# The gMLP gate of a two-layer encoder step: bias and value-norm offset moved from TensorE and GpSimd into a table

## The diff under test

For the prompt's blocks the bias products and both GpSimd passes go. Since W_s (n g + o) + b = g (W_s n) + (W_s o + b), with n the normalised value, g the gain and o the offset, the second term depends on the layer alone. It is made once for each layer (`constant`: a GpSimd cast of the offset to bf16, one bias product and four weight products, a ScalarE copy to `ctab`). VectorE's normalisation now writes bf16 itself. The gate of two blocks shares one full bank; the products of all four blocks come in down slot 5 (16 products, two banks). VectorE then makes, for each bank, two passes in place over PSUM (128 x 256 each: times gain, plus table) and one multiplication with `u` over 512 columns, in slots 5 and 6. The sample's gate keeps its bias product and its GpSimd work. The tile of gain and offset now lies in the rotary table's tile, loaded only in stages 0 and 2.

```diff
--- before.py
+++ after.py
@@ -32,7 +32,7 @@
 LEND = 28
 BACK = 2 * NFT
 
-C_GMIX, C_GFFN, C_CONV, C_FCW, C_PSC, C_SINK = 0, 8, 16, 22, 22 + 132, 22 + 132 + 2
+C_GMIX, C_GFFN, C_CONV, C_FCW, C_PSC, C_LNG = 0, 8, 16, 22, 22 + 132, 22 + 132 + 2
 C_LAYER = 22 + 132 + 4
 C_INVW = 2 * C_LAYER
 C_RC = C_INVW + 2
@@ -96,6 +96,7 @@
         fw = inp["ffn_conv_w"][l]
         colt[:, o + C_FCW:o + C_FCW + 132] = fw.reshape(3, 44, 128).transpose(2, 1, 0).reshape(128, 132)
         colt[:, o + C_PSC:o + C_PSC + 2] = inp["pool_scale"][l].reshape(2, 128).T
+        colt[:, o + C_LNG:o + C_LNG + 2] = inp["gmlp_ln_g"][l].reshape(2, 128).T
         sk = inp["attn_sink"][l]
         for h in range(4):
             hh, x = h // 2, h % 2
@@ -201,6 +202,7 @@
         self.qw = 32 if sm else 64
         self.eos = [0] if sm else [0, 1]
         self.pooled = m["pooled"][2] if sm else m["pooled"]
+        self.ng = 1 if sm else 2
 
     def windows(self, qb):
         if self.sm:
@@ -242,7 +244,7 @@
         return None
 
     setup = fin_sq = fin_sum = fin_rs = fin_y = fin_store = x_load = state_mix = state_ffn = state_save = norm_sq = norm_sum = norm_rs = norm_hn = tables = piece
-    norm_acc = proj_q = proj_k = conv_h = conv_c = conv_b = proj_u = gelu_u = value = value_rs = value_ln = gate = pool_in = pool_mean = pool_out = piece
+    norm_acc = proj_q = proj_k = conv_h = conv_c = conv_b = proj_u = gelu_u = value = value_rs = value_ln = constant = gate = gated = pool_in = pool_mean = pool_out = piece
     scores = exps = softmax = turn = attend = back = history = out = up = up_tail = halo = down_first = down = piece
     opening_stores = first_tiles = m_load = f_load = f_store = m_store = end = piece
 
@@ -315,6 +317,7 @@
         self.conv(samp, 1)
         self.state_save("c", samp)
         self.value_rs(main)
+        self.constant(main)
         self.pool_in(main, 0)
         self.attend(main, 0)
         self.scores(main, 2)
@@ -349,9 +352,9 @@
         self.pool_out(main, 1)
         self.gate(main, 0)
         self.gate(main, 1)
+        self.gated(main, 0)
         self.back(main, 3)
-        self.gate(main, 2)
-        self.gate(main, 3)
+        self.gated(main, 1)
         self.history(main)
         self.opening_stores()
         self.value(samp, 0)
@@ -381,6 +384,7 @@
         self.norm_sq(main, "F", 2)
         self.norm_sum(main, "F", 1)
         self.gate(samp, 0)
+        self.gated(samp, 0)
         self.out(main, 6)
         self.out(main, 7)
         self.norm_sq(main, "F", 3)
@@ -612,6 +616,8 @@
             if not both:
                 self.m_load(s, 10)
         if d == 2:
+            if cast(main.i):
+                self.constant(main)
             self.value_ln(main, 0)
             self.value_ln(main, 1)
         if d == 3:
@@ -655,6 +661,7 @@
         if d == 9:
             if both:
                 self.gate(mp[1], 0)
+                self.gated(mp[1], 0)
                 self.pool_out(mp[1], 1)
                 self.back(mp[1], 0)
                 self.out(mp[1], 0)
@@ -839,22 +846,45 @@
             ins = e.matmul(b[0:nt, 0:384], lhsT=h, rhs=w, start=k == 0, stop=k == 7)
         ins.then_inc(*s.pe_mix.inc("V", *p.id, tb))
 
-    def gate(self, p, tb):
-        e, s, m, nt, l = self.e, self.s, self.m, p.nt, p.l
-        b = self.bank("m", ("G",) + p.id + (tb,), s.dve_mix.at("G", *p.id, tb))
-        if p.i == 0 and p.x == 0 and tb == 0:
+    def constant(self, p):
+
+        e, s, m, l = self.e, self.s, self.m, p.l
+        b = self.bank("m", ("CT", l), s.act_mix.at("CT", l))
+        if l == 0:
             e.wait_ge(*s.ld_cast.at("bsr"))
             e.wait_ge(*s.dve_mix.at("wq"))
+        e.wait_ge(*s.pool_mix.at("lnb", l))
+        self.mix_tokens(p, b, m["lnbb"], 128).then_inc(*s.pe_mix.inc("CT", l))
+
+    def mix_tokens(self, p, b, v, nt):
+
+        e, m, l = self.e, self.m, p.l
         bv = b[:].rearrange("p (g t) -> p g t", g=4)
         bb = m["bsr"][:, l * 256:(l + 1) * 256].rearrange("p (g t) -> p g t", g=2)
         e.matmul(bv[:, 0:2, 0:nt], lhsT=m["bsr"][:, DEPTH * 256:DEPTH * 256 + 128], rhs=bb[:, :, 0:nt], start=True, stop=False)
-        e.wait_ge(*s.pool_mix.at("vln", *p.id, tb))
-        v = self.c.vln(p, tb)
         for g in range(4):
             gp, gq = g // 2, g % 2
             wo = (l * 4 + g) * 128
             ins = e.matmul(bv[gq * 64:(gq + 1) * 64, gp, 0:nt], lhsT=v[0:nt, g * 64:(g + 1) * 64], rhs=m["wmT"][0:nt, wo:wo + nt], start=False, stop=g >= 2)
-        ins.then_inc(*s.pe_mix.inc("G", *p.id, tb))
+        return ins
+
+    def gate(self, p, z):
+        e, s, m, l = self.e, self.s, self.m, p.l
+        b = self.bank("m", ("G",) + p.id + (z,), s.dve_mix.at("G", *p.id, z))
+        if p.sm:
+            e.wait_ge(*s.pool_mix.at("vln", *p.id, 0))
+            self.mix_tokens(p, b, self.c.vln(p, 0), p.nt).then_inc(*s.pe_mix.inc("G", *p.id, z))
+            return
+        bv = b[:].rearrange("p (z g t) -> p z g t", z=2, g=2)
+        for y in range(2):
+            tb = 2 * z + y
+            e.wait_ge(*s.dve_mix.at("ln", *p.id, tb))
+            v = self.c.vln(p, tb)
+            for g in range(4):
+                gp, gq = g // 2, g % 2
+                wo = (l * 4 + g) * 128
+                ins = e.matmul(bv[gq * 64:(gq + 1) * 64, y, gp, :], lhsT=v[:, g * 64:(g + 1) * 64], rhs=m["wmT"][:, wo:wo + 128], start=True, stop=True)
+        ins.then_inc(*s.pe_mix.inc("G", *p.id, z))
 
     def pool_in(self, p, hf):
         self.proj(p, "P%d" % hf, 14 + hf, self.s.act_mix.at("P", hf, *p.id))
@@ -939,7 +969,7 @@
         b = self.bank("m", ("wo",) + p.id + (c,), s.dve_x.at("wo", *p.id, c))
         for q, k in enumerate(KORDER):
             if c == 0 and k == 4:
-                e.wait_ge(*s.dve_mix.at("G", *p.id, p.nb - 1))
+                e.wait_ge(*s.dve_mix.at("G", *p.id, p.ng - 1))
             if c == 0 and k == 6:
                 e.wait_ge(*s.act_mix.at("W", 1, *p.id))
             if c == 0 and k == 0:
@@ -1108,7 +1138,7 @@
     def gelu_u(self, p):
         e, s = self.e, self.s
         if p.prev:
-            e.wait_ge(*s.dve_mix.at("G", *p.prev, p.nb - 1))
+            e.wait_ge(*s.dve_mix.at("G", *p.prev, p.ng - 1))
         for hf in range(2):
             e.wait_ge(*s.pe_mix.at("U%d" % hf, *p.id))
             self.act(p.ubuf[:, hf, 0:p.n], self.ps("U%d" % hf, *p.id)[:, 0:p.n], AF.Gelu_apprx_tanh).then_inc(*s.act_mix.inc("U", hf, *p.id))
@@ -1123,11 +1153,16 @@
                 e.wait_ge(*s.dve_mix.at("vhist", *p.same))
         gb = self.c.gv_before(p)
         if gb:
-            e.wait_ge(*s.pe_mix.at("G", *gb, 0 if gb[1] else 1 if p.x else 3))
+            e.wait_ge(*s.pe_mix.at("G", *gb, 0 if gb[1] else 1))
         if p.sm and p.prev:
             e.wait_ge(*s.st_gv.at(*p.prev))
         self.act(p.vt[0:nt, 1 + tb, :], b[0:nt, 0:128], AF.Copy).then_inc(*s.act_mix.inc("Vc", *p.id, tb))
         self.act(self.m["gv"][0:nt, tb, :], b[0:nt, 128:384], AF.Gelu_apprx_tanh).then_inc(*s.act_mix.inc("V", *p.id, tb))
+
+    def constant(self, p):
+        e, s, l = self.e, self.s, p.l
+        e.wait_ge(*s.pe_mix.at("CT", l))
+        self.act(self.m["ctab"][:, l].rearrange("p g t -> p (g t)"), self.ps("CT", l)[:, 0:256], AF.Copy).then_inc(*s.act_mix.inc("CT", l))
 
     def value_rs(self, p):
         e, s, nt, nb = self.e, self.s, p.nt, p.nb
@@ -1402,21 +1437,40 @@
         e, s, m, nt = self.e, self.s, self.m, p.nt
         e.wait_ge(*s.act_mix.at("lnr", *p.id))
         gv = m["gv"][0:nt, tb, :]
-        e.tensor_scalar(out=gv, in0=gv, scalar1=m["mv"][0:nt, tb, 0:1], scalar2=m["lnr"][0:nt, tb:tb + 1], op0=ALU.subtract, op1=ALU.mult).then_inc(*s.dve_mix.inc("ln", *p.id, tb))
+        out = gv if p.sm else self.c.vln(p, tb)
+        if cast(p.i) and not p.sm and tb == 0:
+            e.wait_ge(*s.pe_mix.at("CT", p.l))
+        if tb and not p.sm:
+            e.wait_ge(*s.dve_mix.at("ln", *p.id, tb - 1))
+        e.tensor_scalar(out=out, in0=gv, scalar1=m["mv"][0:nt, tb, 0:1], scalar2=m["lnr"][0:nt, tb:tb + 1], op0=ALU.subtract, op1=ALU.mult).then_inc(*s.dve_mix.inc("ln", *p.id, tb))
         if p.sm:
             lnb = m["bct"][0:nt, 256:512]
             e.wait_ge(*s.pool_mix.at("lng", *p.id, tb))
             e.tensor_tensor(out=gv, in0=gv, in1=lnb, op=ALU.add).then_inc(*s.dve_mix.inc("lnb", *p.id, tb))
 
-    def gate(self, p, tb):
-        e, s, nt = self.e, self.s, p.nt
-        if tb == 0 and p.prev:
+    def gated(self, p, z):
+        e, s, nt, key = self.e, self.s, p.nt, p.id + (z,)
+        if z == 0 and p.prev:
             e.wait_ge(*s.pe_mix.at("wo", *p.prev, 7))
-        e.wait_ge(*s.pe_mix.at("G", *p.id, tb))
+        e.wait_ge(*s.pe_mix.at("G", *key))
         e.wait_ge(*s.act_mix.at("U", 1, *p.id))
-        i0 = self.ps("G", *p.id, tb)[:, 0:256].rearrange("p (g t) -> p g t", g=2)[:, :, 0:nt]
-        t = slice(tb * 128, tb * 128 + nt)
```

(60 more changed lines are left out.)

## The program it belongs to

```python
def layernorm(x, g, b):
    xf = x.astype(jnp.float32)
    mu = jnp.mean(xf, axis=-1, keepdims=True)
    var = jnp.mean(jnp.square(xf - mu), axis=-1, keepdims=True)
    y = (xf - mu) * lax.rsqrt(var + NORM_EPS) * g.astype(jnp.float32) + b.astype(jnp.float32)
    return y.astype(x.dtype)
...
def spatial_gating(u, v, ln_g, ln_b, w_s, b_s, first_chunk):
    # gMLP: u * (W_s LN(v) + b) inside 128-position chunks, W_s block-lower-triangular at CHUNK granularity
    u = jax.nn.gelu(u)
    v = layernorm(jax.nn.gelu(v), ln_g, ln_b)
    bsz, t_len, _ = v.shape
    ii = jnp.arange(GMLP_CHUNK)
    mask = (ii[None, :] // CHUNK) <= (ii[:, None] // CHUNK)   # [i, j]
    wm = jnp.where(mask[None], w_s, jnp.zeros_like(w_s))      # (G, 128, 128)
    ...
        nc = t_len // GMLP_CHUNK
        vb = v.reshape(bsz, nc, GMLP_CHUNK, GMLP_GROUPS, GMLP_GROUP_DIM)
        s = jnp.einsum('gij,bcjgd->bcigd', wm, vb) + b_s.T[None, None, :, :, None]
    return u * s.reshape(bsz, t_len, W_GMLP), v
...
def trunk_layer(x, lp, pos0, past):
    h = rmsnorm(x, lp['g_mix'])
    z = h @ lp['w_in']                                          # (B, T, 2048)
    q, k, v, c_b, c_c, c_h, g_u, g_v, p_in = jnp.split(z, split_points(), axis=-1)
    ...
    x = x + jnp.concatenate([o_attn, o_conv, o_gmlp, o_pool], axis=-1) @ lp['w_out']
    up = rmsnorm(x, lp['g_ffn']) @ lp['w_up']                   # (B, T, 2*2816)
    up, ffn_state = causal_dwconv(up, ffn_past, lp['ffn_conv_w'])
    gate, val = jnp.split(up, 2, axis=-1)
    x = x + (jax.nn.silu(gate) * val) @ lp['w_down']
```

## Baseline

| what | value |
|---|---|
| time, median of 3 runs | 2869.41 us (2868.68 to 2870.03) |
| profiled execution, span of the slowest core | 2870.1 us (cores 2858.5 to 2870.1) |
| TensorE matmul busy | 2703.9 us, 94% |
| VectorE busy | 1893.2 us, 66% |
| ScalarE busy | 1529.3 us, 53% |
| GpSimd busy | 1571.7 us, 55% |
| chain that ended last | PE 75%, DVE 10%, issue 6%, ACT 5%, POOL 2%, DMA 1% |
| mean granted TensorE clock, core 6 | 0.986 |

### One profiled run, no edit

The page is one execution under the profiler, slowest core; times in us unless marked ns, Lnnn a source line. Parts: engine busy times, 40 slices in busy tenths (PEclk is TensorE's granted clock), DMA queues, the critical chain, the costliest instruction groups (busy, mean ns, idle before and its releaser), DMA issues.

```text
span 2870.1 us, 55995 instructions; the slowest of 8 cores (2858.5 to 2870.1 us)
## 1 busy us (share of the span) xinstructions
PE 2703.9 (94%) x14715; PEld 1268.5 (44%) x15000; DVE 1893.2 (66%) x4089; ACT 1529.3 (53%) x3231; POOL 1571.7 (55%) x1734
## 2 busy tenths in 40 slices
PE   5799999899999999999999999999999999999997
PEld 2344444344344444444444444444444444444443
DVE  5675575674766758476675947757594875758573
ACT  3465554654655545455554546555555654545462
POOL 3476554664656446465555546544565654546463
PEclk9899999999999999999999999999999999999999
DMA  9997956987646554444654644354464545444353
GB/s 182 250 199 174 234 128 153 205 206 201 199 134 195 168 155 144 134 155 129 195 173 146 205 127 168 128 164 141 152 202 127 195 126 168 141 147 147 114 184 118
DMA packets 160656, 474.58 MB, mean 165 GB/s; under 512 B 21854, under 2 KB 23520, under 8 KB 160352
## 3 DMA queue, kind: packets, MB, share of 16 engines
q1 hardware_dynamic: 144912, 423.23, 46.2%
q0 software_dynamic: 15440, 47.75, 11.0%
HBM read 453.54 MB, written 65.12 MB: 181 GB/s over the span
## 4 chain that ended last, share of the span: by engine, by line
PE 75%; DVE 10%; issue 6%; ACT 5%; POOL 2%; DMA 1%; DVEq 0%; ACTq 0%; POOLq 0%; another core or an unknown queue 0%; SPq 0%
PE psb L970 30%; PE psb L1018 18%; PE psb L802 10%; PE psb L948 8%; PE psb L839 3%; DVE cc L1534 1%; ACT cc L1031 1%; DVE cc L1530 1%; PE psb L992 1%; ACT L1031 1%; PE psb L993 1%; DMA im_u<-wsF 1%; POOL act L1591 1%; DVE ast L1465 1%; DVE gv L1405 1%
## 5 line engine op out<-in xcount | busy, mean ns | idle before, releaser
L970 PE MATMUL psb<-hnF,wsF 128*128 128x512 bf16 x4839 | 1093.4, 379 | 27.4 <-DVE fhalo L1540 15.1
L1031 ACT ACTIVATE cc<-psb,coltS 128x512 f32<-128x512 f32 x704 | 476.1, 688 | 524.6 <-PE psb L970 421.4
L970 PEld LDWEIGHTS psb<-hnF,wsF 128*128 128x128 bf16 x4928 | 479.7, 98 | 612.2 <-issue 40.3
L1018 PE MATMUL psb<-act,wsF 128*128 128x512 bf16 x2491 | 596.7, 381 | 11.5 <-POOL act L1591 3.2
L1591 POOL TENSOR_TENSOR cc<-cc,ct 128x511 f32<-128x511 f32 x352 | 446.8, 1269 | 179.1 <-DVE fhalo L1540 115.8
L1591 POOL TENSOR_TENSOR act<-cc 128x512 bf16<-128x512 f32 x352 | 461.2, 1313 | 9.5 <-ACT cc L1031 9.5
L802 PE MATMUL psb<-hnM,wsM 128*128 128x512 bf16 x1530 | 364.3, 381 | 11.9 <-DVE mixT L1379 3.2
L1018 PEld LDWEIGHTS psb<-act,wsF 128*128 128x128 bf16 x2596 | 244.7, 98 | 288.2 <-issue 16.5
L1530 DVE SCALAR_TENSOR_TENSOR cc<-psb,coltS,cc 128x511 f32<-128x511 f32 x352 | 262.2, 745 | 165.8 <-ACT cc L1031 165.5
L1534 DVE SCALAR_TENSOR_TENSOR cc<-psb,coltS,cc 128x510 f32<-128x510 f32 x352 | 261.7, 743 | 77.2 <-ACT ct L1031 75.4
L1532 DVE SCALAR_TENSOR_TENSOR cc<-psb,coltS,cc 128x510 f32<-128x510 f32 x352 | 263.4, 748 | 37.0 <-DVE cc L1530 0.5
(11 more groups left out here) (233 smaller groups left out, 3378.1 us busy)
## 6 DMA issues: line engine op xcount, KB each, us to landing
wsF<-im_u SPq DMA_DIRECT2D x300, 512.0 KB, 4.1
wsM<-im_m SPq DMA_DIRECT2D x168, 512.0 KB, 4.1
wsF<-im_d SPq DMA_DIRECT2D x218, 352.0 KB, 3.0
xT<-x_p SPq DMA_DIRECT2D x64, 256.0 KB, 5.1
y_p<-xT SPq DMA_DIRECT2D x64, 256.0 KB, 3.0
xT<-wu POOLq DMA_DIRECT2D x22, 512.0 KB, 14.7
im_u<-xT SPq DMA_DIRECT2D x22, 512.0 KB, 14.4
wsF<-wu POOLq DMA_DIRECT2D x22, 512.0 KB, 12.3
```

The source lines that it names most:

```text
L970: ins = e.matmul(b[:, p.sm * h * 256:p.sm * h * 256 + n], lhsT=wt[:, o:o + 128], rhs=p.hnF[:, k, 0:n], start=k == 0, stop=k == 7)
L1018: ins = e.matmul(b[:, 0:q.n], lhsT=wt[:, k * 128:(k + 1) * 128], rhs=q.act[:, half * HK + k, 0:q.n], start=half == 0 and k == 0, stop=half ...
L1031: return self.e.activation(out=out, in_=in_, func=func, **kw)
```

## Timing with the edit

The edit cost 0.58% of the run time.

| | before | after |
|---|---|---|
| median | 2870.03 us | 2888.36 us |
| ratio of the two | | 1.0058, 95% interval 1.0046 to 1.0069 |
| spans of the eight cores in the profiled runs | 2858.5 to 2870.1 us | 2870.6 to 2887.2 us |

The account below looks back on a forecast made before the run. The prediction took TensorE to bound the kernel where the change acts. Its terms, -13.4 + 0.9 + 3 - 2 + 1 = -10.5 us, gave 2859 us, range 2850 to 2868.

Parts of the forecast that it names:

- Time taken from TensorE: Gate in the down slots: one bias product of 0.21 us fewer for each of 64 blocks, 13.4 us gained.
- VectorE's work: Slots 5 and 6: gate passes add some 1.5 us a step, a fifth expected to show, counted as 3 us lost.
- The tables: Two tables cost TensorE 0.9 us; in the opening their inputs are waited for earlier, 1 us lost.
- GpSimd's relief: GpSimd loses 6.52 us a step beside VectorE: values ready sooner, VectorE's passes less disturbed, 2 us gained.
- The way named for a slower result: Slots 3 to 6: VectorE nearly full, delaying attention copies and bank freeing one for one, 24 us; 2881 us; slower 0.07.

## Looking back

### Why the prediction was wrong: VectorE's longer gate was counted at 3 us, and two new waits not at all

The prediction was 2859 us, faster by 10.5 us; the kernel became slower by 0.58% (interval 0.46 to 0.69), 16.6 us.

The main cause: the change took work from TensorE, the engine that bounds the kernel, and made it wait longer than that in three other places. Steps are counted here from one unit's first statistics pass on VectorE to the next unit's, as means over the cores.

- In the step where the second layer begins, TensorE waited 8.6 us for a 0.40 us GpSimd cast that stood behind the pooling sums. With only this cast put one slot earlier, the time between that step and the next fell from 215.0 to 205.9 us (205.4 before the change).
- In step after step VectorE's longer gate kept TensorE waiting at the second pooling product. With the two added passes taken out of the changed kernel, the eleven steps in the middle of the kernel (4 to 15) fell from 1854.9 to 1841.1 us (1848.4 before), and TensorE's waits for the pooled means between 650 and 2700 us from 14.8 to 1.1.
- A new wait between two normalisations added 6.1 us to the same eleven steps when put alone into the kernel before, and gave back 2.8 us when taken out of the changed one.

Point by point:

- **Time taken from TensorE, counted at 13.4 us for 64 bias products.** Right in kind, and not far off. With the bias products alone taken out of the kernel before, the ratio was 0.9962 (0.9945 to 0.9978), about 11 us. In the eleven steps TensorE's work fell by 11.1 us on the core read, 0.25 us for each product instead of the 0.21 counted, but the time by only 5.9, as TensorE then came early to the pooled means and to the values.
- **VectorE's work, counted at 1.5 us a step more, of which a fifth would show, 3 us in all.** The amount was right: a gate of two blocks takes 1.67 us instead of 0.74 to 0.87. What of it shows was wrong, and this is the step that failed. Without the added passes the eleven steps were 13.8 us shorter, 1.25 us a step, some 20 us over sixteen steps at that rate (an estimate). The argument looked only at the copies of the attention rows and at the output projection. The next thing that TensorE takes from VectorE is the means for the second pooling product, and they had no time to spare: in a step of the kernel before they were ready at 1358.73 us and the product began at 1358.87, the same distance (0.14 and 0.15 us) as in the changed kernel, where it waits for them.
- **The tables, counted at 0.9 us of TensorE and 1 us in the opening.** No loss shows in the opening, whose first two steps took 1.0 us less than before. For the second layer's table this counted only the products. What the table waits for, in another engine's order, was left out, and it cost 9.1 us, a part of it by the clock: at a mean grant of 0.65 behind the stall, eleven matmuls took 3.65 us instead of 2.55.
- **A wait that the sum did not have.** Writing the normalised values over the block before needs a wait between two normalisations, in plain sight in the diff. It lengthens two passes from 0.74 to 0.93 us, and that is enough to put a pass over four elements behind a GpSimd pass (1.03 instead of 0.17 us) and to hold up the exponentials and the score bank. With this wait alone in the kernel before, the 6.1 us in the eleven steps were 3.6 us of more idle time and 2.5 us of longer matmuls on the core read, some of them at the half clock behind a wait of 1.6 us.
- **GpSimd's relief, counted at 2 us gained.** VectorE was relieved: its busy time grew by 7.4 us only, where the longer gates alone make over 25 (16 steps of 1.6 us). Whether TensorE gained by it no run shows. On core 6 the VectorE pass that makes the pooled means took over 1 us 17 times of 32 before and never after, but the small copy ahead of it took over 0.6 us 14 times of 36 instead of once.
- **The way named for a slower result, 2881 us.** It put a one-for-one delay on the attention copies. The passes did cost nearly one for one (1.25 of some 1.6 us a step), but at another consumer, and with the two other waits the time came out beyond it.

In the eleven steps the parts fit together: 13.8 us for the passes and 2.8 for the wait between normalisations make 16.6, against 6.5 us lost plus the 9.1 to 11.1 us of work that TensorE was spared. What stays open: waits move into each other when one goes, so the two prices need not simply add, as the 6.1 us of the same wait in the kernel before shows; all three mended in one kernel wasn't run. Nor does a run explain why in the profiled runs the slowest core lost 17.1 us and the mean core 13.2.

### What to carry to other kernels

When work moves off the engine that bounds the kernel, follow the receiving engine's order forward to the first thing the bounding engine takes from it, and read the spare time there, not the receiver's busy share: 66% busy hid a place with nothing to spare. Price every new wait in a diff, single ones too: a value that is made once still costs a full stall if its producer stands behind a long queue. And if a piece is made shorter by a reused buffer, ask what wait the reuse brings; some 0.2 us in front of a pass that then ran into GpSimd's cost 0.55 us a step.

### What the runs showed of the hardware that was not expected

A VectorE pass over 4 elements a partition took 0.17 us when it started 0.14 us ahead of a GpSimd pass and 1.03 us when it started 0.06 us behind one; the added passes, with one input in PSUM and one in SBUF, took 0.87 or 0.88 us for two in all 32 pairs of core 6, also in the 8 pairs during which GpSimd had a pass running. The Trainium skill ("SBUF — State Buffer", Who interferes with whom) says that a VectorE instruction with at most one SBUF input, outside the modes that use both ports, doesn't contend with GpSimd; the 8 pairs agree.
